# A hybrid decoder layer on eight cores: repeated waits left out, and work of the first block moved between engines

**Profile.** How to read it: one execution, slowest core, us unless ns; L and a number is a source line. 1 busy time by engine, 2 the same in 40 slices (tenths; PEclk the granted TensorE clock), 3 DMA queues, 4 the chain that set the end, 5 groups by cost and what they waited for, 6 DMA issues and landing times.

```text
span 1532.5 us, 40308 instructions; the slowest of 8 cores (1520.8 to 1532.5 us)
## 1 busy us (share of the span) xinstructions
PE 1198.0 (78%) x14318; PEld 654.6 (43%) x14318; DVE 736.8 (48%) x1362; ACT 566.3 (37%) x1127; POOL 367.6 (24%) x872
## 2 busy tenths in 40 slices
PE   3786434977988888876998959766898898799896
PEld 1344333433444444433444535533454443455442
DVE  3433667423556455243665536232666556343225
ACT  2452232245445233354444133336455323233104
POOL 3521432113334211104233102003333211212000
PEclk9886766997999999978999979977999999899998
DMA  7842126532545596524564866213444388455461
GB/s 146 154 80 48 59 110 147 98 61 51 97 94 93 117 181 164 95 39 75 99 112 104 160 149 143 54 30 63 84 84 84 63 153 208 72 105 100 75 120 69
DMA packets 31342, 154.80 MB, mean 101 GB/s; under 512 B 3888, under 2 KB 9008, under 8 KB 17328
## 3 DMA queue, kind: packets, MB, share of 16 engines
q0 software_dynamic: 18720, 113.94, 42.6%
q1 hardware_dynamic: 12432, 38.30, 7.4%
HBM read 251.33 MB, written 15.55 MB: 174 GB/s over the span
## 4 chain that ended last, share of the span: by engine, by line
PE 64%; issue 13%; ACT 9%; DVE 8%; POOL 2%; DMA 2%; DVEq 0%; ACTq 0%; POOLq 0%; SPq 0%
PE pb L1014 19%; PE pb L1053 10%; PE pb L732 8%; PE pb L1001 4%; PE pb L818 3%; PE pb L1036 3%; PE pb L1079 2%; PE pb L717 2%; PE pb L721 2%; PE pb L706 1%; PE pb L841 1%; PE pb L887 1%; PE pb L906 1%; ACT sig L1309 1%; PE pb L753 1%
## 5 line engine op out<-in xcount | busy, mean ns | idle before, releaser
L1014 PE MATMUL pb<-hTf,wr 128*128 128x512 bf16 x1408 | 336.4, 386 | 6.1 <-issue 3.2
L1014 PEld LDWEIGHTS pb<-hTf,wr 128*128 128x128 bf16 x1408 | 132.5, 99 | 153.9 <-issue 26.2
L1053 PE MATMUL pb<-wr,uniA 128*128 128x512 bf16 x704 | 166.5, 389 | 12.8 <-DVE uniA L1686 7.9
L732 PE MATMUL pb<-hTa,wr 128*128 128x512 bf16 x512 | 146.9, 443 | 23.5 <-ACT sig L1209 16.5
L1053 PEld LDWEIGHTS pb<-wr,uniA 128*128 128x128 bf16 x704 | 68.0, 100 | 89.5 <-issue 20.5
L1255 ACT ACTIVATE PTm<-pb 128x512 bf16<-128x512 f32 x98 | 58.4, 596 | 106.1 <-PE pb L887 106.0
L732 PEld LDWEIGHTS pb<-hTa,wr 128*128 128x128 bf16 x512 | 53.4, 111 | 99.5 <-issue 64.9
L1686 DVE SCALAR_TENSOR_TENSOR uniA<-pb,consts_sb,sig 128x512 bf16<-128x512 f32 x88 | 62.0, 746 | 65.2 <-ACT sig L1309 65.2
L706 PE MATMUL pb<-ident_b,hb 128*128 128x128 bf16 x408 | 36.5, 243 | 60.3 <-DVE hb L1363 49.3
L1548 DVE CAST Pm<-pb 128x512 bf16<-128x512 f32 x81 | 55.5, 686 | 50.7 <-PE pb L892 50.7
L1739 POOL DMA_DIRECT2D wr<-w_up x44 | 26.2, 596 | 223.2 <-PE pb L1014 158.0
(11 more groups left out here) (350 smaller groups left out, 2201.3 us busy)
## 6 DMA issues: line engine op xcount, KB each, us to landing
wr<-w_up POOLq DMA_DIRECT2D x44, 1024.0 KB, 8.7
wr<-w_in POOLq DMA_DIRECT2D x24, 1024.0 KB, 9.5
wr<-w_down POOLq DMA_DIRECT2D x16, 1024.0 KB, 9.1
wr<-w_pg POOLq DMA_DIRECT2D x8, 1024.0 KB, 10.1
y_p<-uniC SPq DMA_DIRECT2D x16, 512.0 KB, 3.1
uniC<-x_p SPq DMA_DIRECT2D x13, 512.0 KB, 7.6
uniA<-x_p SPq DMA_DIRECT2D x13, 512.0 KB, 19.4
wr<-w_down POOLq DMA_DIRECT2D x8, 768.0 KB, 8.1
```

The lines of the kernel that those rows point to most:

```text
L732: ins = pe.matmul(o[:, 0:c1 - c0], lhsT=w[:, kc, (c % 4) * 128:(c % 4 + 1) * 128], rhs=hta(c0, c1)[:, kc, :], start=kc == 0, stop=kc == 7)
L1014: ins = pe.matmul(o[:, 0:c1 - c0], lhsT=wbuf(("wu", b, i))[:, kc, q * 128:(q + 1) * 128], rhs=htf(c0, c1)[:, kc, :], start=kc == 0, stop=k ...
L1053: ins = pe.matmul(bank("down", b, h, t), lhsT=act_rows(t * 128, t * 128 + 128)[:, k0 + kk, :], rhs=wbuf(("wd", b, h, g))[:, kk, :], start= ...
```

**Starting point.**

| | us |
|---|---|
| median of 3 runs | 1533.6 (1532.16 to 1535.95) |
| the profiled execution | 1533.59, span 1532.5 |
| TensorE matmul busy | 1198.0 (78%) |
| VectorE busy | 736.8 (48%) |
| ScalarE busy | 566.3 (37%) |
| GpSimd busy | 367.6 (24%) |
| mean granted TensorE clock of the cores | 0.902 to 0.908 |

**Reference program.**

```python
BATCH, SEQ, D_MODEL = 8, 2048, 1024
DEC_BATCH, DEC_SEQ = 128, 8
CONF_WIDTH, CONF_K, DN_HEADS, DN_HEAD_DIM, DN_CONV_K = 512, 31, 4, 128, 4
D_FF, FFN_CONV_K = 2816, 3

def _conformer_conv(val, gate, buf, w, b, ln_g, ln_b):
    glu = val * jax.nn.sigmoid(gate)
    c, new_buf = _causal_dwconv(glu, buf, w, b)
    cf = c.astype(jnp.float32)
    mu = jnp.mean(cf, axis=-1, keepdims=True)
    var = jnp.mean(jnp.square(cf - mu), axis=-1, keepdims=True)
    n = (cf - mu) * lax.rsqrt(var + EPS) * ln_g.astype(jnp.float32) + ln_b.astype(jnp.float32)
    return jax.nn.silu(n).astype(val.dtype), new_buf

def _gated_delta_chunked(q, k, v, g, beta, S0):
    ...
    sol = lax.linalg.triangular_solve(a_low, rhs, left_side=True, lower=True, unit_diagonal=True)
    u, w = sol[..., :Dv], sol[..., Dv:]
    ...
    def step(S, xs):
        u_i, w_i, qk_i, qd_i, kd_i, gt_i = xs
        v_new = u_i - jnp.einsum('bhck,bhkv->bhcv', w_i, S)
        o_i = jnp.einsum('bhck,bhkv->bhcv', qd_i, S) + jnp.einsum('bhij,bhjv->bhiv', qk_i, v_new)
        S = S * gt_i + jnp.einsum('bhck,bhcv->bhkv', kd_i, v_new)
        return S, o_i

def _layer(x, p, conf_buf, dn_buf, S, ffn_buf, ...):
    u = _rmsnorm(x, norm_mix_g) @ w_in
    c_val, c_gate, qkv, z, b_in, a_in = _split_cols(u)
    conf_out, _ = _conformer_conv(c_val, c_gate, conf_buf, ...)
    qkv_c = silu(_causal_dwconv(qkv, dn_buf, dn_conv_w))      # then l2norm of q and k
    o, S_new = _gated_delta_chunked(q, k, v, g, beta, S)
    o = _rmsnorm(o, dn_norm_g) * silu(z)
    x = x + concat(conf_out, o) @ w_out
    up, _ = _causal_dwconv(_rmsnorm(x, norm_ffn_g) @ w_up, ffn_buf, ffn_conv_w, ffn_conv_b)
    gate, val = split(up, 2)
    x = x + (silu(gate) * val) @ w_down
    return x + (p @ w_ple) * sigmoid(x @ w_ple_gate), ...      # final RMSNorm behind it
```

**Patch.**

- Every engine's program waits through a small object that remembers, for each semaphore, the highest value already waited for, and leaves out a wait that it implies. Some waits are put in another order, and some are put among the matmuls ahead of the one that needs them. The wait ahead of w_down is split over its three groups of rows.
- In the first block alone, LayerNorm's sums over the four channel groups (of the values and of their squares) are accumulated by fp32 matmuls, where VectorE added them, and Rm + P Rm is accumulated in PSUM by an identity matmul, with ScalarE copying the result out, where VectorE added.
- The decay of the sample states becomes one multiplication on GpSimd for each head; VectorE adds the product in four operations, where sixteen did both. The casts of the states to bf16 move one step ahead in the schedule.

In the diff the lines that only changed from `engine.wait_ge` to `engine_at.wait_ge` stand as context, in their new form.

```diff
--- before.py
+++ after.py
@@ -222,6 +222,8 @@
     with_heads = tiles[1] + tiles[2][:4]
     for n in range(len(heads)):
         with_heads.insert(2 + n * 3, heads[n])
+        if n % 2 == 0:
+            with_heads[1 + n * 3] = with_heads[1 + n * 3] + [("statesc", b, sample, n // 2)]
     return [[("eb", b, sample)]] + tile_steps(b, sample) + tiles[0] + [[("eg", b, sample)]] + with_heads + tiles[2][4:] + out_norm(b, npt - 1)
 
...
         self.value[key] = (sem, self.total[sem])
         return by
+
+
+class Passed:
+
+
+    def __init__(self, engine):
+        self.engine = engine
+        self.value = {}
+
+    def wait_ge(self, s, v):
+
+        if v > self.value.get(id(s), 0):
+            self.value[id(s)] = v
+            self.engine.wait_ge(s, v)
 
 
...
     convx = uniA[:, 0:1024].bitcast(F32).rearrange("p (k n) -> p k n", n=128)
 
+    lnsq_b0 = (sqt[0][:], sqt[1][:], sg[1][:], sg[0][:])
+
     def part(main, extra, c0, c1):
 
...
         def take(*key, readers=1, ring="all"):
             banks.take(key, readers, ring)
-            wait_bank(*key)
+            pe_at.wait_ge(*bank_ready(*key))
             return bank(*key)
 
...
                     for kc in range(8):
                         ins = pe.matmul(o[:, 0:c1 - c0], lhsT=w[:, kc, (c % 4) * 128:(c % 4 + 1) * 128], rhs=hta(c0, c1)[:, kc, :], start=kc == 0, stop=kc == 7)
+                        if r == 0 and c in (4, 8, 12) and 2 <= kc < 5:
+                            pe_at.wait_ge(*drained("qkv", b, c - 6 + kc, last_range(b)))
+                        if r == 0 and c in (4, 8, 12) and kc == 5:
+                            pe_at.wait_ge(*done("qhead", b, c - 1))
+                        if r == 0 and c == 0 and b and 2 <= kc < 5:
+                            pe_at.wait_ge(*drained("gluv", b, kc - 2, last_range(b)))
+                        if r == 0 and c == 0 and b and kc == 5:
+                            pe_at.wait_ge(*done("cbp_head", b))
                     ins.then_inc(*fills("qkv", b, c, r))
                     last_of(("wi", b, 2 + c // 4), ("qkv", b, c, r))
...
                 cs = range(u[2] * 4, u[2] * 4 + 4)
                 pe_at.wait_ge(*done("dgq", u[2]))
-                for c in cs:
-                    pe.wait_ge(*done("qhead", b, c))
+                pe_at.wait_ge(*done("qhead", b, cs[-1]))
                 for r, (c0, c1) in enumerate(rngs(b)):
                     for c in cs:
...
                 for name in ("lnm", "lnq"):
                     banks.held.discard(banks.of[(name, b, u[3])][0])
+            elif kind == "ln" and u[2] in (1, 2) and b == 0:
+                name = "lnm" if u[2] == 1 else "lnq"
+                o = take(name, b, 0, readers=2 if u[2] == 1 else 1)
+                for k in range(4):
+                    if u[2] == 1:
+                        pe_at.wait_ge(*drained("cconv", b, k, 0))
+                    else:
+                        pe_at.wait_ge(*done("lnsq", b, k, 0))
+                    ins = pe.matmul(o, lhsT=odiv_f[:], rhs=conv_rows(0, 512)[:, k, :] if u[2] == 1 else lnsq_b0[k], start=k == 0, stop=k == 3)
+                ins.then_inc(*fills(name, b, 0))
+                banks.held.add(banks.of[(name, b, 0)][0])
             elif kind == "ln" and u[2] == 2:
                 r = u[3]
...
                     pe_at.wait_ge(*drained("lT", b, t, lvl))
                 for h in range(4):
-                    ins = pe.matmul(o[:, tcols(h)], lhsT=PT[:, h, :], rhs=R[:, h, :], start=True, stop=True)
+                    if b == 0:
+                        pe.matmul(o[:, tcols(h)], lhsT=ident_b[:], rhs=R[:, h, :], start=True, stop=False)
+                    ins = pe.matmul(o[:, tcols(h)], lhsT=PT[:, h, :], rhs=R[:, h, :], start=b > 0, stop=True)
                 ins.then_inc(*fills("rup", b, t, lvl))
             elif kind == "otail":
...
                     for kc in range(8):
                         ins = pe.matmul(o[:, 0:c1 - c0], lhsT=wbuf(("wu", b, i))[:, kc, q * 128:(q + 1) * 128], rhs=htf(c0, c1)[:, kc, :], start=kc == 0, stop=kc == 7)
+                        if r == 0 and q == 3 and kc == 4:
+                            pe_at.wait_ge(*done("uhead", b, i, 4))
+                        if r == 0 and q == 0 and i and kc in (2, 4):
+                            pe_at.wait_ge(*drained("up", b, i - 1, kc // 2, last_range(b)))
                     ins.then_inc(*fills("up", b, i, q, r))
                     last_of(("wu", b, i), ("up", b, i, q, r))
...
                 i = u[2]
                 ui = i % 2
-                pe.wait_ge(*done("dgf", b, i))
-                for q in range(4):
-                    pe.wait_ge(*done("uhead", b, i, q))
+                pe_at.wait_ge(*done("uhead", b, i, 4))
                 for r, (c0, c1) in enumerate(rngs(b)):
                     n = min(c1, L) - c0
...
                 h, g, t = u[2], u[3], u[4]
                 k0, nk = ((0, 8), (8, 8), (16, 6))[g]
-                if h == 0 and g == 0 and t == 0:
-                    for i in range(11):
+                if h == 0 and t == 0:
+                    for i in range(k0 // 2, (k0 + nk) // 2):
                         for r in range(len(rngs(b))):
                             pe_at.wait_ge(*drained("fconv", b, i, 2, r))
...
                     for reader in sig_readers[-2:]:
                         act_at.wait_ge(*reader)
-                    for k in range(3):
+                    for k in range(3 if b else 4):
                         act_at.wait_ge(*drained("cconv", b, k, r))
-                        act.activation(out=(sqt[0], sqt[1], sg[1])[k][:, 0:n], in_=conv_rows(r, n)[:, k, :], func=AF.Square).then_inc(*sig("lnsq", b, k, r))
-                elif u[2] == 1:
+                        act.activation(out=(sqt[0], sqt[1], sg[1], sg[0])[k][:, 0:n], in_=conv_rows(r, n)[:, k, :], func=AF.Square).then_inc(*sig("lnsq", b, k, r))
+                elif u[2] == 1 and b:
                     act_at.wait_ge(*done("lnsqsum", b, 0, r))
                     act.activation(out=sqt[1][:, 0:n], in_=conv_rows(r, n)[:, 3, :], func=AF.Square).then_inc(*sig("lnsq", b, 3, r))
...
             elif kind == "lvl":
                 t, lvl = u[2], u[3]
+                if lvl > 3:
+                    act_at.wait_ge(*filled("rup", b, t, lvl - 3))
                 act_at.wait_ge(*filled("lT", b, t, lvl))
-                if lvl >= 3:
-                    act.wait_ge(*filled("rup", b, t, lvl - 3) if lvl > 3 else filled("lT", b, t, lvl))
                 act.activation(out=hb4(PTm[lvl % 3][:]), in_=bank("lT", b, t, lvl), func=AF.Identity).then_inc(*drains("lT", b, t, lvl))
+            elif kind == "rup" and b == 0:
+                t, lvl = u[2], u[3]
+                act_at.wait_ge(*filled("rup", b, t, lvl))
+                act.activation(out=hb4(Rm[lvl % 2][:]), in_=bank("rup", b, t, lvl), func=AF.Identity).then_inc(*drains("rup", b, t, lvl))
             elif kind == "uw":
                 t = u[2]
-                act.wait_ge(*filled("u", b, t))
                 if t >= npt:
                     for tt in range(nt):
...
                 elif prompt_before(b, t):
                     act_at.wait_ge(*done("osum", *prompt_before(b, t), 3))
+                act_at.wait_ge(*filled("u", b, t))
                 act.activation(out=hb4(of_tile(b, t, u_sb, u_s)[:]), in_=bank("u", b, t), func=AF.Identity).then_inc(*drains("u", b, t))
             elif kind == "stateo":
...
                 act_at.wait_ge(*filled("eg", b, t))
                 act.activation(out=egts.rearrange("p s h -> p (s h)"), in_=bank("eg", b, t)[:, 0:64], func=AF.Exp).then_inc(*drains("eg", b, t))
-            elif kind == "statesv":
+            elif kind == "statesc":
                 h = u[3]
                 act_at.wait_ge(*done("S0f_in%d" % (h % 2), h))
...
                 n = rngs(b)[r][1] - rngs(b)[r][0]
                 cv = conv_rows(r, n)
-                if u[2] == 0:
+                if u[2] == 0 and b:
                     if r:
                         dve_at.wait_ge(*done("lnn", b, 0))
...
                             dve_at.wait_ge(*done("lnsum", b, k - 1, r))
                         dve.tensor_tensor(out=sg[0][:, 0:n], in0=sg[0][:, 0:n] if k else cv[:, 0, :], in1=cv[:, k + 1, :], op=ALU.add).then_inc(*sig("lnsum", b, k, r))
-                elif u[2] == 1:
+                elif u[2] == 1 and b:
                     for k, other in enumerate((sqt[1], sg[1], sqt[1])):
                         dve_at.wait_ge(*done("lnsq", b, k + 1, r))
...
                 elif prompt_before(b, t):
                     dve_at.wait_ge(*filled("o", *prompt_before(b, t)))
+                dve_at.wait_ge(*filled("kk", b, t))
                 dve.tensor_tensor(out=hb4(A_bf[:]), in0=bank("kk", b, t), in1=hb4(Em[:]), op=ALU.mult).then_inc(*drains("kk", b, t))
                 dve_at.wait_ge(*filled("qk", b, t))
...
                     dve_at.wait_ge(*filled("lP", b, t, lvl))
```

(78 more changed lines are left out.)

586 lines of the change are left out of this document (293 added, 293 removed).

**Predicted.** The prediction took TensorE to bound the kernel past the first block, and VectorE's queue and round trips to pace the first block. It summed 25 us from waits and 6 net there to 31 us: 1503 us, range 1482 to 1525.

**After the run.** New time over old: 0.963, so faster.

The changed kernel takes 1478.0 us (median; 1472.9 to 1479.1) against 1532.9 us: the ratio is 0.963, 95% interval 0.9605 to 0.9659. In some runs the cores of a die show a lower clock and the time is longer; the times here leave these out, which leaves three or four runs of a kernel, but two of the first block's moves alone and one of the changed kernel with LayerNorm's sums back on VectorE.

The account below looks back on a forecast made before the run.

Parts of the forecast that it names:

- the waits: TensorE past the first block, mainly ahead of the FFN convolutions and w_down: dropping, moving and splitting waits gives back 25 us.
- the moves in the first block: First block, 150 to 250 us, paced by VectorE's queue and round trips: relief less new costs, taken as 6 us net.
- the inverse's additions: VectorE loses 26 Rm additions of 0.68 us, 17.7 us, not all first block; TensorE's identity matmuls cost roughly 0.4 us a level.
- the state update: VectorE loses a third of its 16.9 us: sixteen 0.26 us operations a head become four of about 0.68.
- the casts: Casts of the states a step ahead take away part of waits like the 8.22 us one.
- LayerNorm's sums: Six more fp32 sums on TensorE, two passes of 0.84 us each: some 10 us, mostly where it idles.
- The decay on GpSimd: Four times 1.27 us, 5 us a head, behind GpSimd's other work, and VectorE must wait for it.
- The prediction's way to the other side: Each head's decay holds VectorE's queue 6 us longer, fp32 sums add 10 us: 1540 us; slower given 0.07.
- the FFN convolutions: Ahead of each, TensorE works through some ten waits mostly holding, 17.7 us; some 12 us expected back.
- w_down: Its first matmul waits for all eleven groups though it reads four, 7.9 us; some 7 us expected back.
- the other convolutions and the short waits: Other convolutions, and short waits of the three engines behind them: about 6 us expected back.

**Why the forecast had the direction right and the size wrong.**

The prediction said: faster, by 31 us, 25 from the waits and 6 from the moves in the first block. Measured are 55 us (1533 to 1478 us). With the changes of the waits alone the kernel took 1501.3 us where it took 1533 (32 us); with the first block's moves alone 1515 us (19 us). Both together are the main cause, the waits with the larger share, and the term furthest off is that of the first block.

**The first block: 6 us forecast, 19 measured (21 at the first w_out).** The prediction listed the relief of VectorE by the inverse's additions, the state update and the casts. It charged TensorE some 10 us for LayerNorm's sums and entered no relief of VectorE for them, and then guessed the net. That is the step that failed. Undoing one move at a time in the changed kernel shows it: with LayerNorm's sums back on VectorE the stretch from the conformer's convolution to w_out is 8.3 us longer, the largest of the four; casts 4.1, decay 3.1, the inverse's additions 0. These three make 7.2 us together, near the 6 forecast, but by luck: the largest relief that the prediction named, the inverse's additions, gave nothing there. In the kernel before, LayerNorm's share was to be seen:

```profile
160.50 2.05 DVE L1491 TENSOR_TENSOR sig<-uniC 128x512 f32<-128x512 f32 x1
...
162.65 2.25 DVE L1491 TENSOR_TENSOR sig<-sig,uniC 128x512 f32<-128x512 f32 x2
...
172.65 1.19 PE L830 MATMUL pb<-sig,odiv_f 128*128 128x512 f32 x1 [7.88 <-DVE hTf L1593]
```

TensorE stood still for 7.9 us ahead of the sums (L830), since VectorE's queue was busy with six additions from 160.5 to 171.1 us, 9.5 us of work. Their size is the second thing: an fp32 addition of two SBUF operands takes 0.69 us there at best, and 1.5 to 2.2 beside GpSimd's long operations. In the changed kernel TensorE does it:

```profile
161.06 4.22 PE L856 MATMUL pb<-uniC,odiv_f 128*128 128x512 f32 x8
...
166.61 1.96 PE L856 MATMUL pb<-sqt,odiv_f 128*128 128x512 f32 x4
...
168.40 1.88 PE L856 MATMUL pb<-sig,odiv_f 128*128 128x512 f32 x4
```

Eight fp32 matmuls, two passes each, cost 8.1 us in sum, where the two of the kernel before took 4.0: 4 us more. The prediction priced the six more at 10 us, by the 0.84 us that one pass lasts in the mean. That mean mixes the clock's two levels and leaves out that passes overlap: here, at a granted clock of 1.00 for all but the first few, a pass lasts 0.59 us and the next begins after 0.43; in the kernel before, at 0.50, a pass lasted 1.06 us and the next began after 0.85. The Trainium skill bears on the additions: "SBUF — State Buffer", section "SBUF: two separate sides", says that a VectorE operation with two SBUF inputs and a GpSimd operation that reads SBUF lock each other out for a whole instruction. The trace agrees: 0.69 us becomes 2.2, and 3.9 beside the decay of 4.1 us once LayerNorm's sums are put back, while the state update's sixteen additions with one operand in PSUM last 0.68 us each, with GpSimd busy or idle.

**The decay on GpSimd: feared, and harmless.** The prediction's way to the other side had it holding VectorE 6 us a head. It estimated 5 us from four times a smaller operation; the measured one is 3.75. And no engine waits for it: GpSimd has made its masked copies one head ahead, so the decay runs while TensorE does the head's products. With decay and update back on VectorE w_out came 1.9 us later and the kernel took 1485.8 us.

**The inverse's additions: expected large, worth little there.** 20 additions of 0.68 us left VectorE's queue, ScalarE and TensorE took them over (12 us each). Undone, the stretch behind the convolution stays at 102.6 us; the 3 us at w_out arise before it, and the whole kernel took 1483.5 us.

**The waits: 25 us forecast, 32 measured.** The mechanism holds: waits whose conditions hold still take time in TensorE's queue, and a wait for all of w_down's input came too early. With repeated waits left out alone the idle time ahead of the FFN convolutions fell from 17.7 to 5.0 us and the kernel gained 11 us; with waits also put among earlier matmuls and w_down's wait split it gained 32. The terms were too small: the FFN convolutions were given 12 of their 17.7 us, where all but about 1 goes; w_down 7, where its two rows sum to 12.7 and all of it goes. The prediction took the row named for VectorE and left out that of the last block, put down to "issue":

```profile
PE pb L1053 <- issue: 4.8, 1, 4.8
```

There 44 waits stand ahead of the first matmul (two ranges of eleven groups, two banks each), and with the repeated ones left out 3.2 us remained, put down to VectorE. Behind the first w_out the kernel with all changes of the waits is 40 us shorter than the one before; TensorE idles 33 us less there, of which 31 at these two consumers (18 and 12.6, medians of the cores, whatever the wait is put down to). The first w_out comes 6 us later, which takes part of it back. Of the 6 us that the prediction gave to the other convolutions and the short waits, the convolutions on q, k and v got back 3.8 us of idle time, about as much as TensorE now idles more ahead of w_up (3.2); the order of waits on VectorE and ScalarE made no difference (with the old order kept the ratio was 0.979 as well), and leaving out the repeated ones on the other engines too gave 3 us (11 against 8), within the intervals.

**One cost not foreseen.** With repeated waits left out the first w_out came 3 us later, with all changes of the waits 6, though TensorE had less to do ahead of it. TensorE's idle time in the conformer's convolution of the first block grew: from 112 to 150 us it was 11.2 us before, all "issue", and 15.0 in the changed kernel from 108 to 150. The difference is one long stop:

```profile
113.17 1.46 PE L841 MATMUL pb<-cbp,dgc 32*32 32x384 bf16 x104
119.54 0.84 PE L841 MATMUL pb<-cbp,dgc 32*32 32x384 bf16 x24 [4.91 <-issue]
```

In the changed kernel, with all changes of the waits alone and with only the repeated ones left out, 23 of the 24 cores have one such stop of 4.1 to 6.0 us in this convolution. In the kernel before none is longer than 2.5 us, and with the first block's moves alone, the waits as they were, none longer than 3.0. What the convolution waits for is told below.

What stays open: the two gains measured apart make 51 us, the whole 55 to 56. With LayerNorm's sums put back the kernel took 1500.3 us, 22 more than the changed one, and these are not all theirs: 7.5 show at the first w_out, and more than half of the rest are two stops of TensorE in the next block, 3.4 and 4.8 us in the median of the cores, which the changed kernel has not. That such a stop comes and goes with the number of instructions ahead of it is shown for the one in the conformer's convolution, which leaving out repeated waits alone brings; for these two it is argued and was not tried. The other three moves, taken back one by one, also cost 2.5 to 6 us more in the kernel's time than at the first w_out, and why is not shown.

**What to carry to other kernels.**

Count the waits ahead of a short burst of matmuls, drop those an earlier wait implies, and put the rest among matmuls that run anyway; split a wait for a whole buffer by what each step reads. Where a queue sets the pace, list every operation in it between two of the pace-setting waits, not only the ones that come to mind, and take their durations from that stretch: beside GpSimd an addition of two SBUF operands took 2.2 us, and once 3.9, where it takes 0.69 alone. A row "waited for nothing that the profile shows" ahead of a big consumer is part of that consumer's wait and belongs in the sum (here 4.8 of w_down's 12.7 us).

**What the runs showed of the hardware.**

A convolution of small matmuls is paced by the arrival of its instructions. In the changed kernel the conformer's convolution runs in bursts:

```profile
140.01 1.26 PE L841 MATMUL pb<-hTf,dgc 32*32 32x128 bf16 x128 [1.71 <-issue]
143.47 1.46 PE L841 MATMUL pb<-hTf,dgc 32*32 32x128 bf16 x128 [2.19 <-issue]
146.92 0.80 PE L841 MATMUL pb<-hTf,dgc 32*32 32x128 bf16 x59 [2.00 <-issue]
```

128 matmuls and their 128 weight loads run in 1.3 to 1.5 us, and then TensorE waits about 2 us. The trace has a 16 KB block on the instruction queue from 137.4 to 138.8, 141.1 to 142.1 and 144.5 to 145.6 us, and a burst begins 1.2 to 1.4 us after each has landed. Nothing else was on the DMA engines (137 to 148 us, DMA view of the changed kernel):

```profile
q8 instruction: 3, 0.05, 2.0%
```

It is so throughout: on the eight cores, TensorE stands still for more than 1 us between two matmuls of this convolution in the first block 58 times, and every time it goes on 1.2 to 1.6 us after such a block has landed (in the kernel before 48 times, 1.3 to 1.6 us).

"Runtime: NRT & Kernel Launch" of the Trainium skill, section "Instruction fetch mechanics", has instructions fetched in blocks of 16 KiB, 256 instructions, and calls the cost mostly hidden. The block size fits, 128 pairs; hidden it is not here, about 2 us of every 3.5. Beside large transfers the block comes later still. Over the whole span of the changed kernel's eight cores 30 stops of more than 3 us end so, and in each the DMA engines were at least 89% busy in the 3 us before the block began; for the 138 stops of 0.5 to 2.6 us they were idle in the median. With LayerNorm's sums put back, and a weight load of 1 MB under way, TensorE stopped for 4.7 us between two matmuls of a group, and the granted clock was 0.50 behind it. So leaving out instructions moves the places where such blocks begin, by which a change of the waits can gain or lose some us far from where it acts.
